# Moving waits and first work at the stage changes of a two-layer encoder kernel

### What is the reference?

```python
for i in range(DEPTH):                      # DEPTH = 2
    if i < N_A_LAYERS:                      # layer 0
        h, sh, st = _rwkv7_mixer(x, ...)    # r, k, v, gate products, scan over tokens, w_out
    else:                                   # layer 1
        if i == N_A_LAYERS:
            k, v = _shared_kv(x, kv_ln_g, kv_ln_b, w_kv)
        h = _swa_mixer(x, k, v, ...)        # q and gate products, attention, w_out
    x = _layer_norm(DEEPNORM_ALPHA * x + h, ln_g[i], ln_b[i])
    x = x + jax.nn.sigmoid(x @ ple_w_gate[i]) * (p[i] @ ple_w_proj[i])
```

### What does the change do?

The waits for the stores of one stage are put behind the first work of the next one, in the value, scan, first output and attention stages; buffers are laid out in another order for this. In the scan's start the score products and their evictions stand ahead of part of the fills. Eight pieces of the attention's weights are fetched during the output stage, four before. In attention the first four query blocks stand ahead of the key transposes, and GpSimd makes the bf16 copy of x. In the output stages the sample's norm sums and transposes come later.

```diff
@@ phase_a1: buffers in another order
-        stage = [sb(f"stage{i}", [P, HB, P]) for i in range(4)]
+        ep, kku, am, kp = (sb(n, [P, HALF]) for n in ("ep", "kku", "am", "kp"))
...
+        stage = [sb(f"stage{i}", [P, HB, P]) for i in range(4)]
+        em, ee = twice("em"), twice("ee")
+        bonus = twice("bonus", HH)
@@ phase_a2, ScalarE (GpSimd and VectorE alike)
             cuts.take_high(act, 0, range(3))
-            early.wait_for_stores(act)
             high_and_rough(0, (V,))
...
             cuts.take_high(act, 3, range(2))
+            early.wait_for_stores(act)
             high_and_rough(1, (V,))
@@ phase_a3, SyncE
             sp.wait_ge(s_y_stored, 16)
-            sp.wait_ge(out_sems["state"], 48)
@@ phase_a3, TensorE
-            pe.wait_ge(zeroed, 1)
             for q in range(TWOS):
                 scores(0, q)
+            pe.wait_ge(zeroed, 2)
             for q in range(4):
                 turn(0, q)
@@ phase_a3, VectorE
+            nc.vector.tensor_copy(ident16[:, :], m["ident"]).then_inc(zeroed, 1)
+            for q in range(2):
+                take_scores(0, q)
             for i in range(3):
                 nc.vector.tensor_copy(mp[i][:, :, :], m["ident"].unsqueeze(1).to_broadcast([P, NH, P])).then_inc(mp_set, 1)
+                if i == 0:
+                    take_scores(0, 2)
+            take_scores(0, 3)
             gates_out.wait_for_stores(dve)
             nc.vector.memset(st[:, :, :], 0.0).then_inc(zeroed, 1)
-            nc.vector.tensor_copy(ident16[:, :], m["ident"]).then_inc(mp_set, 1)
-            dve.wait_ge(mp_set, len(LEVELS) + 1)
-            for q in range(TWOS):
-                take_scores(0, q)
+            dve.wait_ge(mp_set, len(LEVELS))
@@ phase_out, SyncE
+                if t == n_tiles + 1 and fed:
+                    sp.wait_ge(gate_filled, 2 * n_tiles)
+                    for k in range(HB):
+                        load_ahead(sp, fed.rooms[HB + k], blocks(io["b_w_in"][0]), k, halves[1], fed.pieces[HB + k])
...
-            if shared:
-                sp.wait_ge(kv_stored, 16 * n_tiles)
-                sp.wait_ge(out_sems["kv"], 32 + 16 * GROUPS)
-                sp.wait_ge(s_stored, 2 * 16 * GROUPS)
@@ phase_out, TensorE
-                        if second and h == 0:
-                            s_mean(1)
                 if second:
+                    s_mean(1)
                     turn_z()
-                    s_turn(2)
...
                         gemm(nc, pproj[:, :], pT[1 - par_], w_proj, cols).then_inc(proj_filled, 1)
+                        if second and h == 0:
+                            s_turn(2)
@@ phase_b, SyncE
+            last.wait_for_stores(sp)
             sp.wait_ge(sample_zeroed, 2)
-            cuts.load(sp, 0)
             for i in range(KV):
...
-            cuts.load(sp, 1)
+            cuts.load(sp, 2)
@@ phase_b, TensorE
             s_turn_x()
+            pe.wait_ge(turn_taken, count)
+            pe.wait_ge(rough_ready, N)
+            pe.wait_ge(s_rough_ready, 1)
+            pe.wait_ge(s_low_ready, 1)
+            for i in range(HB):
+                q_block(i)
             for tile in range(KV):
...
+            for i in range(HB, NB):
+                q_block(i)
             pe.wait_ge(turn_taken, FIRST)
-            pe.wait_ge(rough_ready, N)
-            pe.wait_ge(s_rough_ready, 1)
-            pe.wait_ge(s_low_ready, 1)
-            for i in range(NB):
-                q_block(i)
@@ phase_b, ScalarE and GpSimd
-                act.wait_ge(high_ready, 2 * t + 2)
-                nc.scalar.copy(xT[2][:, :, rows(t)], xT[0][:, :, rows(t)].bitcast(F32)).then_inc(rough_ready, 1)
+            cuts.take_high(act, 0)
+            last.wait_for_stores(act)
             s_take_x()
-            cuts.take_high(act, 0)
+            cuts.take_high(act, 1)
+            for i in range(HB):
+                take_q(i)
...
+        @block.gpsimd
+        def _(pool):
+            for t in range(N):
+                pool.wait_ge(high_ready, 2 * t + 2)
+                nc.gpsimd.tensor_copy(xT[2][:, :, rows(t)], xT[0][:, :, rows(t)].bitcast(F32)).then_inc(rough_ready, 1)
@@ new
+class RowStores:
+    def wait_for_stores(self, eng):
+        eng.wait_ge(self.kv, 16 * (HALO + OWN))
+        eng.wait_ge(self.outputs, 32 + 16 * GROUPS)
+        eng.wait_ge(self.sample, 2 * 16 * GROUPS)
+        for i in range(2):
+            eng.wait_ge(self.x1[i], 16 * ((HALO + OWN + 1 - i) // 2))
```

More of the change, by code:

```diff
@@ L241, in phase_a1 @@
         twice = lambda name, n=HALF: [sb(f"{name}{i}", [P, n]) for i in range(2)]
[L242 to L245, removed]
+        ta, ks = twice("ta"), sb("ks", [P, HALF])
+        at, rt = twice("at"), twice("rt")
         bias = sb("bias", [P, 2, 3])
@@ L249, in phase_a1 @@
         tw = twice("tw")
-        ep, kku, am, kp = (sb(n, [P, HALF]) for n in ("ep", "kku", "am", "kp"))
         place = nc.sbuf_base
@@ L256, in phase_a1 @@
         ss, rn = sb("ss", [P, HH]), sb("rn", [P, HH])
+        bh, kh = twice("bh"), twice("kh")
+        stage = [sb(f"stage{i}", [P, HB, P]) for i in range(4)]
+        em, ee = twice("em"), twice("ee")
+        bonus = twice("bonus", HH)
         bank = lambda name: ctx.enter_context(nc.psum_tensor("a1_" + name, [P, 512], F32))
@@ L785, with __init__ @@
     PIECES = HB
-    def __init__(self, nc, sem, parts, room, loaded=None):
+    def __init__(self, nc, sem, parts, room, loaded=None, again=None):
         self.nc, self.parts, self.room = nc, parts, room
+        self.again = again or len(room)
         self.ahead = len(room) if loaded else 0
@@ L791, in __init__, with place @@
         self.high_ready, self.low_ready = sem("cut_high"), sem("cut_low")
+    def place(self, n):
+        k = len(self.room)
+        if n < k:
+            return n, 0, 0
+        return (n - k) % self.again, (n - k) // self.again + 1, n - self.again + 1 if n >= k + self.again else (n - k) + 1
     def pieces(self, i, ks):
@@ L796, in pieces @@
             n, at = i * self.PIECES + k, slice(2 * k, 2 * k + 2)
-            room = self.room[n % len(self.room)][:, :].rearrange("p (j c) -> p j c", j=2)
+            room = self.room[self.place(n)[0]][:, :].rearrange("p (j c) -> p j c", j=2)
             yield n, src[:, at, cols], high[:, at, cols], low[:, at, cols], room
@@ L803, in load @@
                 continue
-            wait(sp, self.low_ready, n - len(self.room) + 1)
-            sp.dma_start(room, src).then_inc(self.loaded[n % len(self.room)], 16)
+            wait(sp, self.low_ready, self.place(n)[2])
+            sp.dma_start(room, src).then_inc(self.loaded[self.place(n)[0]], 16)
     def take_high(self, act, i, ks=None):
         for n, _, high, _, room in self.pieces(i, ks):
-            act.wait_ge(self.loaded[n % len(self.room)], 16 * (n // len(self.room) + 1))
+            act.wait_ge(self.loaded[self.place(n)[0]], 16 * (self.place(n)[1] + 1))
             self.nc.scalar.copy(high, room).then_inc(self.high_ready, 1)
@@ L847, with __init__ @@
 class PiecesAhead:
-    def __init__(self, held, name, offset):
-        self.rooms = [held.view(f"{name}{k}", offset + 4 * D * k, [P, D]) for k in range(HB)]
-        self.pieces = [held.sem(f"{name}_piece{k}") for k in range(HB)]
+    def __init__(self, held, name, offset, *more):
+        self.rooms = [held.view(f"{name}{at}_{k}", at + 4 * D * k, [P, D]) for at in (offset, *more) for k in range(HB)]
+        self.pieces = [held.sem(f"{name}_piece{k}") for k in range(len(self.rooms))]
         self.sems = list(self.pieces)
@@ L892, with __init__ @@
              ("y0", "y1", "sig", "x1", "x0", "z0", "pT0", "c", "z1")]
+class RowStores:
+    def __init__(self, held, out_sems):
+        self.kv, self.sample, self.outputs = held.sem("kv_stored"), held.sem("packed_stored"), out_sems["kv"]
+        self.x1 = [held.sem(f"x1_stored{i}") for i in range(2)]
+    def wait_for_stores(self, eng):
[4 more added lines that the diff above has]
+            eng.wait_ge(self.x1[i], 16 * ((HALO + OWN + 1 - i) // 2))
 class OutAhead:
@@ L1128, in s_mix @@
                     nc.gpsimd.tensor_tensor(s_whole[k][:, :, :], s_whole[k][:, :, :], s_x[:, :, 1:LANES + 1], ALU.add).then_inc(s_mix_ready, 1)
+            low_parts(0)
             early.wait_for_stores(pool)
             nc.gpsimd.memset(s_bonus[:, :], 0.0).then_inc(s_zeroed, 1)
-            low_parts(0)
             make_dx(1)
@@ L1173, in _ @@
             mix(0, (V,))
-            early.wait_for_stores(dve)
             cuts.take_low(dve, 0)
@@ L1178, in _ @@
                 cuts.take_low(dve, i)
+            early.wait_for_stores(dve)
             mix(1, (V,))
@@ L1544, in turn @@
                 pe.wait_ge(na_ready, t * 4 + (q + 1))
-                if t == 0 and q == 0:
-                    pe.wait_ge(mp_set, len(LEVELS) + 1)
                 pe.wait_ge(sc_taken, t * NB + NB)
@@ L1563, in level @@
                         pe.wait_ge(turn_taken, t * 4 + (2 * g + 2))
```

(78 more changed lines are left out.)

### What does the profiler show before the change?

The page is one execution under the profiler, slowest core; times in us unless marked ns, Lnnn a source line. Parts: engine busy times, 40 slices in busy tenths (PEclk is TensorE's granted clock), DMA queues, the critical chain, the costliest instruction groups (busy, mean ns, idle before and its releaser), DMA issues. The chain is left out here.

```text
span 1737.7 us, 39168 instructions; the slowest of 8 cores (1714.3 to 1737.7 us)
## 1 busy us (share of the span) xinstructions
PE 1469.0 (85%) x16416; PEld 1058.8 (61%) x16416; DVE 1083.8 (62%) x1965; ACT 766.4 (44%) x1365; POOL 421.4 (24%) x320
## 2 busy tenths in 40 slices
PE   3889898999948879999999999997777689779788
PEld 2556666655625467777777777776666355366544
DVE  4877778777657366666666666657646543244642
ACT  4556656644445234444444445443333222254531
POOL 0122122211016353333333333332312122100011
PEclk7999999999979979999999999999987799879899
DMA  6354333356675332222222322224335531260440
GB/s 165 109 178 145 134 140 132 130 178 224 214 226 164 124 91 85 75 75 75 75 75 76 85 77 78 72 63 135 94 103 193 183 121 36 81 199 2 120 138 27
DMA packets 136360, 204.02 MB, mean 117 GB/s; under 512 B 58652, under 2 KB 62636, under 8 KB 136184
## 3 DMA queue, kind: packets, MB, share of 16 engines
q1 hardware_dynamic: 136184, 201.50, 37.1%
HBM read 143.69 MB, written 57.79 MB: 116 GB/s over the span
## 5 line engine op out<-in xcount | busy, mean ns | idle before, releaser
L1896 ACT CAST a_tu<-a_pm 128x512 f16<-128x512 f32 x192 | 113.3, 590 | 227.5 <-PE a_pu L1582 227.0
L603 POOL TENSOR_TENSOR a_rn<-a_ss,a_minus_half 128x8 f32<-128x8 f32 x34 | 82.8, 2436 | 395.8 <-DVE a_ss L677 395.8
L773 PE MATMUL a_pk<-a_wk,a_mix_high 128*128 128x512 f32 x272 | 150.9, 555 | 23.7 <-DVE a_wk_low L815 20.2
L2104 DVE TENSOR_TENSOR a_sc<-a_psc,masks 128x512 f32<-128x512 f32 x128 | 82.5, 686 | 108.6 <-PE a_psc L1540 89.9
L2027 POOL TENSOR_TENSOR a_sc<-a_sc,masks 128x512 f32<-128x512 f32 x64 | 93.6, 1463 | 226.8 <-DVE a_sc L2104 226.8
L1580 PE MATMUL a_pm<-a_tu,a_mp 128*128 128x64 f16 x1536 | 118.6, 194 | 28.8 <-DVE a_mp L2142 28.8
L2142 DVE TENSOR_TENSOR a_mp<-a_pm,masks 128x512 f16<-128x512 f32 x192 | 124.5, 681 | 24.3 <-PE a_pm L1570 24.2
L1580 PEld LDWEIGHTS a_pm<-a_tu,a_mp 128*128 128x128 f16 x1536 | 99.5, 98 | 57.9 <-DVE a_mp L2142 39.4
L1582 PE MATMUL a_pu<-a_mp,a_tu 128*128 128x64 f16 x1536 | 117.5, 194 | 0.0
L1896 ACT CAST a_tu<-a_pu 128x512 f16<-128x512 f32 x192 | 114.7, 598 | 0.0
L774 PE MATMUL a_pk<-a_wk,a_mix_low 128*128 128x512 f32 x272 | 108.2, 398 | 0.0
(11 more groups left out here) (522 smaller groups left out, 4104.6 us busy)
## 6 DMA issues: line engine op xcount, KB each, us to landing
factors<-a_stage SPq DMA_DIRECT2D x110, 256.0 KB, 2.5
a_wr<-in_a_w_in SPq DMA_DIRECT2D x8, 2048.0 KB, 9.3
a_xs<-in_x_tiles SPq DMA_DIRECT2D x18, 516.0 KB, 3.9
tok_b<-a_bh SPq DMA_DIRECT2D x34, 256.0 KB, 2.5
tok_k<-a_kh SPq DMA_DIRECT2D x34, 256.0 KB, 2.9
ahead_wv<-in_a_w_in SPq DMA_DIRECT2D x16, 512.0 KB, 6.1
ahead_fac_t<-factors SPq DMA_DIRECT2D x16, 512.0 KB, 4.2
ahead_fac_k<-factors SPq DMA_DIRECT2D x16, 512.0 KB, 5.3
```

The lines of the kernel that those rows point to most:

```text
L603: nc.gpsimd.tensor_tensor(rn[:, :], ss[:, :], minus_half[:, :].to_broadcast([P, HH]), ALU.pow).then_inc(rn_ready, 1)
L773: nc.tensor.matmul(out, high[:, j, :], w_high[:, j, cols], start=(j == 0), stop=False)
L1896: last = nc.scalar.copy(half_cols(tu[t % 2][:, group[g], i, :], b, i), src)
L2104: nc.vector.tensor_tensor(sc[:, 0:2 + t % 2:1 + t % 2, 4 * q + e:4 * q + 4:2, :], psc[e][:, :].rearrange("p (i n c) -> p n i c", i=2, n=2) ...
```

### How long did it take before?

| what | before |
|---|---|
| time, median of 3 runs | 1734.81 us |
| the profiled execution: time | 1739.39 us |
| its span on the slowest core (core 5) | 1737.7 us |
| spans of the eight cores | 1714.3 to 1737.7 us |
| TensorE matmuls busy | 1469.0 us, 85% |
| VectorE busy | 1083.8 us, 62% |
| ScalarE busy | 766.4 us, 44% |
| GpSimd busy | 421.4 us, 24% |
| DMA moved | 204.02 MB, mean 117 GB/s |

### What did the forecast say?

TensorE is busy for most of the span, so the change can act only where it stands still between stages. The terms 3.6 + 3.7 + 6 + 1 + 10 = 24 us give 1710 us, range 1700 to 1727 us.

### Did it help?

Change in run time: -0.63%.

The changed kernel took 1724.92 us (median of 15 runs) against 1736.27 us for the kernel before (median of 15 runs). The ratio is 0.9937, 95% interval 0.9921 to 0.9952: faster by 0.6%, where 1.4% was forecast. Times are medians of all executions, ratios of those alone in which no die ran at a lower clock than usual, as some executions of every kernel do.

The account below looks back on a forecast made before the run.

Parts of the forecast that it names:

- the sample's norm sums: Output stages: two waits for these sums cost 7.9 us together; other work now covers most of it, 6 us saved.
- the attention stage: First x transposes to first query product: queries ahead of keys, eight pieces ready; with store landing and weight waits, 10 us.
- the way in which it would fail: Attention: weight cuts on ScalarE and VectorE hold queries, postponed store waits stall second tiles; 1735 us, no separate chance given.
- The value stage: Projections to values: without store waits ahead, the cast, GpSimd's low part and first value product move up 3.6 us.
- The scan's start: Values to scan: scores start near 603.3 us, fills lie in VectorE's gaps, memset still ahead of the turns; 3.7 us saved.
- The end of the scan: Of 14.4 us there, 1 us expected, since the state stores are probably not the last to land.
- The end of the first output stage: Store landing at the start of the attention stage: some 2 us, counted within attention's 10 us.

### Why the prediction came out as it did

**The main cause of the gain is that the sample's norm sums, with their transposes and evictions, came later in the two output stages.** The kernel before with that part alone took 1723.12 us, ratio 0.9945 (0.9921 to 0.9969); the whole change took 1724.92 us, ratio 0.9937 (0.9921 to 0.9952). With that part put back the changed kernel took 1733.17 us, ratio 0.9976 (0.9960 to 0.9991), so some 0.2% come from the rest. The pieces of that part (the product, the transposes, their evictions) were not tried one by one. The prediction had the mechanism: TensorE stood at a product of two columns whose inputs waited on VectorE behind weight cuts and these behind a fetch, while a large product was ready. It sized it at 6 us by the waits alone (7.9 us). In the second output stage the measure was 6.0 us, 84.9 to 78.9, in the first 0.5 to 4.0 from one execution to another, as part of the wait stayed there: cores that still waited 3.2 to 3.7 us for the sums took 147.7 to 148.7 us, the others 141.5 to 145.0. In the second the time went down by more than the wait of 2.6 to 4.9 us: TensorE ran at the lower of its clock levels (1.2 of 2.4 GHz) for 15.3 us in the first 45 us of that stage and 3.4 us in the rest before, for 12.0 and 0.0 after (medians of the cores).

**The step that failed most was the attention stage: queries ahead of keys, with eight weight pieces in place, were to take most of the stalls away and give 10 us. They gave nothing.** The stage with its gap took 129.4 us before and after. The prediction took the stalls at the keys for time that queries could fill, and did not ask what the queries themselves need. Moved to the front, they wait 6.75 us for four weight cuts on ScalarE and VectorE and for the sample's input, which VectorE makes behind them; the first of these cuts started only 5 us into the stage, behind the evictions of the transposes. The prediction had named this limit as the way in which it would fail, with 1735 us; the limit was there, the time was not, since the output stages gained. Behind it came a second wait, 6.0 us ahead of the scores, from cuts of the gate weights that the same change put late on ScalarE. With the gate cuts moved early this wait fell to 0.6 us and the kernel took 1717.51 us. With the whole old order of that start, and the eight pieces kept, it took 1717.39 us, ratio 0.9902 (0.9871 to 0.9932): the stage fell by 2.0 us ahead of the scores and by 3.8 behind them, where TensorE's clock no longer dropped on six of the eight cores. So the new order cost some 6 us by the trace and took back what the earlier stage start and the eight pieces gave: in the old order the stage with its gap took 123.6 us, against 129.4 before. The intervals of the two ratios overlap, so by time alone this is not certain; the stage rows and the clock say it.

**The value stage, the first of the terms, was to move up by 3.6 us and moved up by 0.4.** The store wait ahead of its first cast went away, as told. But GpSimd's subtraction now runs while VectorE cuts weights without a gap, and took 5.58 us in place of 2.37. With VectorE made to wait for it, it took 2.36 us and the first product came 3.4 us earlier, but nothing is shown to have stayed at the end of the stage (105.6 us from the projections to there, 105.2 to 106.7 in four kernels without that wait), because the gate product then waited for weights that land hardly earlier. So the term was wrong twice: in the price of the step that came next, and in taking a start for an end. The Trainium skill, in "SBUF — State Buffer" under "Who interferes with whom", has it that a VectorE instruction with two inputs in SBUF and a GpSimd instruction that reads SBUF exclude each other and that the later one blocks. The trace agrees for the cut that ran when the subtraction started, with 5.58 us in place of 2.36; but the two cuts behind that one started later than the subtraction, at 503.75 and 504.89 us against 502.72, and still went ahead of it.

**The scan's start was to give 3.7 us and gave 2.9** (22.0 to 19.1 from the last gate product to the first turn). The scores began 4.5 us earlier; then the first turn waited 3.5 us, for two fills of 3.42 us that VectorE made ahead of the last score eviction and for the memset behind it. The prediction had named the memset and taken the fills for hidden, and priced the two too low.

**The end of the scan was to give 1 us and gave 2.1** (14.3 to 12.2). The state stores were the last to land, which the prediction held for improbable: before the change SyncE stood 2.4 us for the sample's. But the 2.1 us are not found at the end of the output stage that follows. With the change whole but for the sums' part the two stretches took 12.2 + 151.1 = 163.3 us, before it 14.3 + 148.7 = 163.0; the wait for the sums in that stage had grown from a median of 5.3 to 7.5 us. **The end of the first output stage gave 1.5 us** of the 2 that were counted.

In all the prediction had 3.6 + 3.7 + 6 + 1 + 10 = 24 us. Measured, in the same order and from the profiled executions, were 0.4, 2.9, 6.5 to 10, 2.1 and 0, together 12 to 15 us. That is somewhat more than the 11 us between the medians of the times; the two profiled executions lie 15.5 us apart (1739.39 and 1723.94). There is luck in the sum: the output stages gave up to 4 us more than the 6 that were counted, which makes up for a part of the largest term, which gave nothing.

What stays open is why TensorE's clock fell late in the attention stage with the gate cuts early. There the stretch from the first score product took a median of 79.3 us. Two of the eight cores had a granted clock of 0.80 all along and took 85; on the other six, 77.6 to 80.4 us, the clock went to its lower level for 6.8 to 10.2 us about 59 us behind the first score product, where TensorE had waited 1.7 to 2.3 us for inputs of the gate product. The kernel with the key transposes first has a wait of 1.7 to 2.0 us at the same place on all cores, and there the clock fell on two of eight; what decides is not shown.

### What carries over to other kernels?

Before moving work to the front of a stage, list what that work itself waits for there; a stall that can be filled is worth only what the filler's own inputs allow. A small product in TensorE's program order whose inputs hang on another engine's queue stalls everything behind it, so put it behind large products that are ready, and look first for such places. A wait that is removed at a start counts only if the next input in line also comes earlier, so read the gain at the stage's end: two of the starts that moved up here, by 3.4 and 2.1 us, left nothing there.

### What did the runs show of the hardware?

GpSimd didn't wait for one VectorE instruction alone. In the changed kernel its subtraction (128x1024, two inputs) started by the profile at 502.72 us, just behind the start of the second of four back-to-back cuts of weights (about 1.2 us each), and ended at 508.30 us, 5.58 later; with VectorE made to wait it took 2.36. So it stood through all the cuts that were left, some 3.2 us, and was not let in between them. In the kernel before it started 0.08 us ahead of the second cut and took 2.37 us; there this cut took 3.38 us, and the four together 6.79 in place of 4.62.

A stall cost more than its length. Behind 6.02 us of idle time ahead of the first score product of attention the granted clock was 0.78 for the next 14 us, in which TensorE made 101 products, against 130 at full clock in the kernel with the key transposes first, which waited 0.5 us there. All eight cores of the changed kernel had 4.9 to 6.1 us of idle time there, and on each the clock went to its lower level between 3.9 us ahead of that product and its start; with the key transposes first, and with the gate cuts early, the idle time was 0.5 to 0.6 us and the clock did so on none.
